# Head norms of a latent-attention layer: two heads' rope parts in one tile

## What was changed

The rope parts of query heads 2p and 2p+1 lie in the lower and upper 64 partitions of one tile, and the key rope is projected twice into both halves. A new helper issues the two halves' products in turn into the two halves of one PSUM bank. The rope squares are added to the first 64 (or last 64) of the nope squares on VectorE, so that one full-height product sums a head. The rotation runs once on the shared key rope (scaled by its gain, before the norm) and once for each pair of query heads: three in place of eight, with a 128-row `rot`. Key heads then take the turned rope times their own reciprocal root.

```diff
-        COS, SIN = HBT[0:ROPE, 0, :], HBT[0:ROPE, 1, :]
+        COS, SIN = HBT[:, 0, :], HBT[:, 1, :]
...
+        def pair_group(pe, g, it, lower, upper):
+
+            pe.wait_ge(proj_taken, it[0] * it[1] + (g - 3))
+            for i, pair in enumerate(zip(lower, upper)):
+                for half, (l, r) in enumerate(pair):
+                    mm = pe.matmul(PS[g % 4][HD * half:HD * half + HD, :], l, r, start=(i == 0), stop=(i == len(lower) - 1))
+            mm.then_inc(proj_done, 1)
...
             for m in range(4):
-                group(pe, LG + GL["lat"] + m, (L, L_GROUPS), channel_products(w, m, HN, width=P if m < 3 else ROPE),
-                      (hn_ready, L * 16 + 3 * KC) if m == 0 else None)
+                if m < 3:
+                    group(pe, LG + GL["lat"] + m, (L, L_GROUPS), channel_products(w, m, HN),
+                          (hn_ready, L * 16 + 3 * KC) if m == 0 else None)
+                else:
+                    cols = channel_products(w, m, HN, width=ROPE)
+                    pair_group(pe, LG + GL["lat"] + m, (L, L_GROUPS), cols, cols)
...
-            for name, c0, width in (("qn", 0, NOPE), ("qr", NOPE, ROPE)):
-                for h in range(MH):
-                    c = h * (NOPE + ROPE) + c0
-                    group(pe, LG + GL[name] + h, gi, [(wq[:, k, c:c + width], QLAT[:, k, :]) for k in range(2)])
+            wqh = wq.rearrange("p k (h c) -> p k h c", c=NOPE + ROPE)
+            for h in range(MH):
+                group(pe, LG + GL["qn"] + h, gi, [(wqh[:, k, h, 0:NOPE], QLAT[:, k, :]) for k in range(2)])
+            for p in range(MH // 2):
+                pair_group(pe, LG + GL["qr"] + p, gi, *([(wqh[:, k, h, NOPE:NOPE + ROPE], QLAT[:, k, :]) for k in range(2)]
+                                                       for h in (2 * p, 2 * p + 1)))
...
+        ROTATED = [KROPE, QR[:, 0, :], QR[:, 1, :]]
+        ROTATE_AT = {0: 0, 2: 1, 4: 2}
+
         def heads_norm_pe(pe, L, beside):
-            def rotate(i):
-                pe.wait_ge(hd_n, L * 8 + (i + 1))
-                if i >= 2:
-                    pe.wait_ge(hd_done, L * 8 + (i - 1))
-                pe.matmul(PS[6 + i % 2][:, :], mask["rot"][0:ROPE, :], head_of(i)[2], start=True, stop=True
-                          ).then_inc(hd_rot, 1)
+            def rotate(x):
+                pe.wait_ge(hd_rope, L * 3 + (x + 1))
+                if x == 2:
+                    pe.wait_ge(hd_done, L * 3 + 1)
+                pe.matmul(PS[6 + x % 2][:, :], mask["rot"], ROTATED[x], start=True, stop=True).then_inc(hd_rot, 1)
...
-                pe.matmul(PS[4 + i % 2][:, :], ones, HEADSQ[:, i % 2, 0, :], start=True, stop=False)
-                pe.matmul(PS[4 + i % 2][:, :], ones[0:ROPE, :], HEADSQ[0:ROPE, i % 2, 1, :], start=False, stop=True).then_inc(hd_ss, 1)
+                pe.matmul(PS[4 + i % 2][:, :], ones, HEADSQ[:, i % 2, :], start=True, stop=True).then_inc(hd_ss, 1)
                 for _ in range(BESIDE):
                     next(beside, None)
-                if i >= 1:
-                    rotate(i - 1)
+                if i in ROTATE_AT:
+                    rotate(ROTATE_AT[i])
                 for _ in range(BESIDE):
                     next(beside, None)
-            rotate(2 * MH - 1)
...
             def squares(i):
-                nope, raw, _, _ = head_of(i)
+                nope, _ = head_of(i)
+                if i in (0, 2):
+                    own(dve.tensor_tensor(QSQ, QR[:, i // 2, :], QR[:, i // 2, :], ALU.mult))
                 if i >= 2:
                     dve.wait_ge(hd_ss, L * 8 + (i - 1))
-                dve.tensor_tensor(HEADSQ[:, i % 2, 0, :], nope, nope, ALU.mult)
-                dve.tensor_tensor(HEADSQ[0:ROPE, i % 2, 1, :], raw, raw, ALU.mult).then_inc(hd_sq, 1)
...
+                at = rope_rows(i) if i < MH else slice(0, ROPE)
+                own(dve.tensor_tensor(HEADSQ[:, i % 2, :], nope, nope, ALU.mult))
+                dve.tensor_tensor(HEADSQ[at, i % 2, :], HEADSQ[at, i % 2, :], QSQ[at] if i < MH else KSQ, ALU.add).then_inc(hd_sq, 1)
...
             dve.wait_ge(proj_taken, L * L_GROUPS + (LG + GL["vm"]))
+            own(dve.tensor_tensor(KSQ, KROPE[0:ROPE, :], KROPE[0:ROPE, :], ALU.mult))
+            dve.tensor_scalar(KROPE, KROPE, vec("gk_rope"), None, ALU.mult).then_inc(hd_rope, 1)
             squares(0)
...
-                dve.scalar_tensor_tensor(rope, raw, vec(g + "_rope")[0:ROPE], r[0:ROPE, :], ALU.mult, ALU.mult).then_inc(hd_n, 1)
-                if i >= 1:
-                    rotate(i - 1)
-            rotate(2 * MH - 1)
+                if i < MH:
+                    ins = dve.scalar_tensor_tensor(QR[at, h // 2, :], QR[at, h // 2, :], vec("gq_rope")[at], r[at], ALU.mult, ALU.mult)
+                else:
+                    if i == MH:
+                        dve.wait_ge(hd_done, L * 3 + 1)
+                    ins = dve.tensor_tensor(KR[at, h // 2, :], KROPE[at, :], r[at], ALU.mult)
+                ins.then_inc(hd_n, 1)
+                if i in (1, 3):
+                    dve.wait_ge(hd_n, L * 8 + (i + 1))
+                    dve.sem_inc(hd_rope, 1)
+                if i in ROTATE_AT:
+                    x = ROTATE_AT[i]
+                    if x:
+                        dve.wait_ge(hd_done, L * 3 + x)
+                    rotate(x)
...
-                    pe.matmul(score(t), QR[:, h, ts_], KR[:, h, 0:n], start=False, stop=True)
+                    pe.matmul(score(t), QR[rope_rows(h), h // 2, ts_], KR[rope_rows(h), h // 2, 0:n], start=False, stop=True)
```

More of the change, by code:

```diff
@@ L56 @@
 B1_GROUPS = 4 + 8 + 4 + 4 + 12 + 4 + 32 + 8 + 4
-L_GROUPS = 4 + 4 + 4 + 4 + 8 + 4 + 4 + 32 + 8 + 2 * FT + 8
-DVE_LAYER = 188
+L_GROUPS = 4 + 4 + 2 + 4 + 4 + 12 + 16 + 16 + 8 + 2 * FT + 8
+DVE_LAYER = 189
 ACT_LAYER = 28
@@ L68, in masks_array @@
     rot = np.zeros((P, P))
-    for m in range(ROPE // 2):
-        rot[m + ROPE // 2, m] = -1.0
-        rot[m, m + ROPE // 2] = 1.0
+    for half in (0, ROPE):
+        for m in range(half, half + ROPE // 2):
+            rot[m + ROPE // 2, m] = -1.0
+            rot[m, m + ROPE // 2] = 1.0
     pc, fc = p % CH, f % CH
@@ L84, in freq_array @@
     inv = (1.0 / (10000.0 ** (np.arange(half, dtype=np.float32) * np.float32(2.0 / ROPE)))).astype(np.float32)
-    return np.concatenate([inv, inv])[:, None]
+    return np.concatenate([inv, inv, inv, inv])[:, None]
 class Own:
@@ L142, in build @@
         SM = sb("SM", [P, 208])
-        FREQ = sb("FREQ", [ROPE, 1])
+        FREQ = sb("FREQ", [P, 1])
         ARENA_N = 21504
@@ L195, in build @@
         hd_ss = sem("hd_ss")
+        hd_rope = sem("hd_rope")
         kd_ready = sem("kd_ready")
@@ L1544, in rope_tables_pool @@
             pool.wait_ge(proj_done, 68)
-            pool.dma_start(COS.bitcast(I32), a["positions_2"].to_broadcast([ROPE, S])).then_inc(pos_in, 16)
+            pool.dma_start(COS.bitcast(I32), a["positions_2"].to_broadcast([P, S])).then_inc(pos_in, 16)
         def rope_tables_dve(dve, own):
@@ L1549, in rope_tables_dve @@
             dve.wait_ge(freq_in, 16)
-            ang, k = TMP[0:ROPE, 0, :], TMP[0:ROPE, 1, :]
+            ang, k = TMP[:, 0, :], TMP[:, 1, :]
             dve.wait_ge(res_added, KC)
@@ L1569, in rope_tables_act @@
             act.activation(COS, COS, ACT.Sin).then_inc(rope_ready, 1)
-        QLAT, KVLAT, KROPE = ar(18944, 2, S), ar(19968, S), ar(20480, S)[0:ROPE, :]
+        QLAT, KVLAT, KROPE = ar(18944, 2, S), ar(19968, S), ar(20480, S)
         SMB = SM[:, 200:204]
@@ L1575, in build @@
         QN, KN, VM = ar(6144, MH, S), ar(8192, MH, S), ar(10240, NT, WA)
-        QR, KR = ar(12288, MH, S)[0:ROPE], ar(14336, MH, S)[0:ROPE]
-        HEADSQ, RTM = ar(16384, 2, 2, S), ar(18432, S)[0:ROPE, :]
+        QR, KR = ar(12288, MH // 2, S), ar(14336, MH // 2, S)
+        HEADSQ, QSQ, KSQ, RTM = ar(16384, 2, S), ar(17408, S), ar(17920, S)[0:ROPE, :], ar(18432, S)
         SPB, ATT = [ar(16384, 1280), ar(17664, 1280)], [ar(18944, 1280), ar(20224, 1280)]
@@ L1597, in build @@
         LG = B1_GROUPS
-        GL = {"lat": 0, "qn": 5, "qr": 9, "kn": 13, "vm": 17, "gate": 32, "branch": 48, "out": 64, "up": 72, "down": 116}
+        GL = {"lat": 0, "qn": 5, "qr": 9, "kn": 11, "vm": 15, "gate": 30, "branch": 46, "out": 62, "up": 70, "down": 114}
         BESIDE = 6
         def sbg(i):
-            return 4 if i == 0 else 20 + i
+            return 4 if i == 0 else 18 + i
         vec = lambda name, i=0: VEC[:, 0, V2[name] + i:V2[name] + i + 1]
@@ L1614, in half @@
             def half(name, r0, c0):
-                pool.dma_start(PACK[r0:r0 + 1, 0, 0:ROPE], lay(L, a[name + "_2"])[:, c0:c0 + ROPE]).then_inc(pack_in, 16)
+                for at in (0, ROPE):
+                    pool.dma_start(PACK[r0:r0 + 1, 0, at:at + ROPE], lay(L, a[name + "_2"])[:, c0:c0 + ROPE]).then_inc(pack_in, 16)
             vrows("g_norm1", V2["g_norm1"], 0, 8)
@@ L1632, in layer_pack_pool @@
```

(48 more changed lines are left out.)

## What the kernel has to compute

```python
u = h @ w_in[l] + b_in[l]
q_lat, kv_lat, k_rope, q_sb, k_sb, v_sb, gate_mla, gate_sb = jnp.split(u, IN_SPLIT_POINTS, axis=-1)
q = (rms_norm(q_lat, g_q_lat[l]) @ w_uq[l]).reshape(b, s, MLA_HEADS, QK_HEAD_DIM)      # 4 heads x (128 + 64)
kv = (rms_norm(kv_lat, g_kv_lat[l]) @ w_ukv[l]).reshape(b, s, MLA_HEADS, QK_NOPE_DIM + V_HEAD_DIM)
k_nope, v_mla = kv[..., :QK_NOPE_DIM], kv[..., QK_NOPE_DIM:]
k_rope_h = jnp.broadcast_to(k_rope[:, :, None, :], (b, s, MLA_HEADS, QK_ROPE_DIM))
k = jnp.concatenate([k_nope, k_rope_h], axis=-1)
q = rms_norm(q, g_q_head[l])
k = rms_norm(k, g_k_head[l])
q = jnp.concatenate([q[..., :QK_NOPE_DIM], rope(q[..., QK_NOPE_DIM:], positions)], axis=-1)
k = jnp.concatenate([k[..., :QK_NOPE_DIM], rope(k[..., QK_NOPE_DIM:], positions)], axis=-1)
y_mla = causal_softmax_attention(q, k, v_mla)
y_sb = stick_breaking_attention(...)                   # from q_sb, k_sb, v_sb
```

## Baseline

| what | value |
|---|---|
| median of 3 runs | 3551.75 us (3551.13 to 3562.22) |
| profiled execution, its own time | 3558.01 us |
| profiled execution, span of the trace | 3556.3 us |
| TensorE matmul busy | 3212.2 us, 90% of the span |
| VectorE busy | 1129.8 us, 32% |
| ScalarE busy | 647.2 us, 18% |
| mean granted TensorE clock | 0.925 |
| head-norm stage of the second layer, 2661.40 to 2770.60 us | 109.20 us, of which TensorE is busy 106.97, VectorE 34.86, ScalarE 18.33; granted clock 1.00 |

### One profiled run, no edit

One profiled execution on the slowest core, in us unless ns is written; L12 is line 12 of the kernel. 1 busy time (PEld: TensorE's weight loads), 2 busy tenths in 40 slices (PEclk: granted clock), 3 DMA queues, 4 the chain that ended last, 5 costly groups with the idle time before them and its releaser, 6 DMA issues.

```text
span 3556.3 us, 31638 instructions
## 1 busy us (share of the span) xinstructions
PE 3212.2 (90%) x12207; PEld 1724.6 (48%) x12207; DVE 1129.8 (32%) x1879; ACT 647.2 (18%) x1152; POOL 188.7 (5%) x228
## 2 busy tenths in 40 slices
PE   5899963786977999978999999999989999999998
PEld 3356442643456778753345444444433544444444
DVE  3434439475771111121331223331013312233310
ACT  1221140310021111113221211110031312111100
POOL 0000001400001111120000000000000000000000
PEclk7955976998988999988999999999999999999999
DMA  6200100176728999972210122222112111122211
GB/s 210 71 0 0 48 1 0 63 267 239 289 115 282 349 348 348 361 248 84 71 45 27 71 71 71 71 71 85 66 39 71 48 48 57 62 71 94 72 65 41
DMA packets 232673, 412.85 MB, mean 116 GB/s; under 512 B 8178, under 2 KB 137758, under 8 KB 232430
## 3 DMA queue, kind: packets, MB, share of 16 engines
q1 hardware_dynamic: 204800, 314.59, 25.5%
q0 software_dynamic: 27232, 95.51, 7.4%
q10 hardware_dynamic: 525, 1.19, 0.1%
HBM read 386.08 MB, written 25.19 MB: 116 GB/s over the span
## 4 chain that ended last, share of the span: by engine, by line
PE 82%; DMA 8%; DVE 4%; issue 3%; ACT 2%; POOL 0%; SPq 0%; ACTq 0%; POOLq 0%; DVEq 0%
PE PSALL L433 50%; PE PSALL L2121 8%; PE PSALL L1474 5%; DMA AR<-idx_rows 4%; PE PSALL L1482 2%; PE PSALL L645 2%; DMA AR<-hn_rows,AR 2%; PE PSALL L664 1%; DMA W<-in_w_branch_b 1%; PE PSALL L403 1%; PE PSALL L1733 1%; PE PSALL L1029 1%; PE PSALL L655 1%; DVE TMP L412 1%; PE PSALL L333 1%
## 5 line engine op out<-in xcount | busy, mean ns | idle before, releaser
L433 PE MATMUL PSALL<-HN,W 128*128 128x512 f32 x2880 | 1270.9, 600 | 48.4 <-DMA W<-in_w_branch_b 31.7
L433 PEld LDWEIGHTS PSALL<-HN,W 128*128 128x128 f32 x2880 | 544.4, 192 | 733.1 <-issue 699.8
L433 PE MATMUL PSALL<-AR,W 128*128 128x512 f32 (+1 forms) x784 | 344.7, 596 | 8.0 <-issue 3.4
L2121 PE MATMUL PSALL<-AR,W 128*128 128x512 f32 x704 | 302.5, 592 | 0.0
L1474 PE MATMUL PSALL<-AR,W 128*128 128x128 f32 x2560 | 291.2, 276 | 6.5 <-DVE AR L1515 6.5
L1474 PEld LDWEIGHTS PSALL<-AR,W 128*128 128x128 f32 x2560 | 288.3, 192 | 9.1 <-issue 9.0
L433 PEld LDWEIGHTS PSALL<-AR,W 128*128 128x128 f32 (+1 forms) x784 | 146.6, 189 | 195.5 <-issue 189.0
L2121 PEld LDWEIGHTS PSALL<-AR,W 128*128 128x128 f32 x704 | 133.8, 190 | 168.4 <-issue 168.4
L2099 DVE TENSOR_SCALAR AR<-AR,VEC 128x512 f32<-128x512 f32 x88 | 42.8, 487 | 390.6 <-ACT AR L2079 390.6
L516 DVE TENSOR_TENSOR H<-H,TMP 128x512 f32<-128x512 f32 x40 | 27.7, 692 | 409.1 <-ACT TMP L501 409.0
L433 PE MATMUL PSALL<-W,HN 128*128 128x512 f32 x320 | 146.1, 609 | 4.4 <-DVE W L987 4.4
(11 more groups left out here) (437 smaller groups left out, 2836.8 us busy)
## 6 DMA issues: line engine op xcount, KB each, us to landing
W<-in_w_up SPq DMA_DIRECT2D x84, 1024.0 KB
W<-in_w_in SPq DMA_DIRECT2D x26, 2048.0 KB
AR<-in_w_ada POOLq DMA_DIRECT2D x24, 2048.0 KB, 8.3
W<-in_w_gate SPq DMA_DIRECT2D x40, 1024.0 KB
W<-in_w_down SPq DMA_DIRECT2D x40, 1024.0 KB
y_rows<-AR SPq DMA_DIRECT2D x40, 512.0 KB, 10.8
AR<-in_ada_w POOLq DMA_DIRECT2D x8, 2048.0 KB, 8.9
W<-in_w_down SPq DMA_DIRECT2D x8, 2048.0 KB
```

The source lines that it names most:

```text
L433: mm = pe.matmul(o, l, r, start=(i == 0), stop=(i == len(products) - 1))
L2121: mm = pe.matmul(PS[g % 4][:, :], w[:, k - k0, m * P:(m + 1) * P], FF[:, k, :], start=(k == 0), stop=(k == FT - 1))
```

## On the chip

The edit saved 1.4% of the run time.

The changed kernel took 3506.44 us (3501.93 to 3511.34) beside 3553.07 us for the kernel before on the same chip: a ratio of 0.9864, interval 0.985 to 0.9878. It is 1.4% faster: 46.6 us between the medians, 43 to 53 us by the interval of the ratio (the ratio isn't the quotient of the two medians). It lies in the stated range (3502 to 3531), close to the stated 3510.

A forecast was written before the change was run, and what follows sets the result against it. TensorE's product chain was taken to bound the head norms; 19.0 - 0.7 + 3.4 = 21.7 us per layer, 43 for two, less a microsecond or two for loads, gave 3510 us, range 3502 to 3531.

The forecast's parts named there:

- the products that fall away: Head norms, per layer: eight rope sums gone from TensorE, 8.4 us; eight rotations replaced by three full-height ones, 5.8 us.
- the time of coming back from each 64-row product: Head norms: 0.2 us extra in six full-height products after a 64-row one; sixteen returns dropped per layer, 3.2 us.
- the shorter wait at the end: End of head norms: TensorE's 2.3 us wait for three VectorE operations shrinks to one ScalarE copy, 0.7; 1.6 us gained.
- The paired projections: Rope projections: if column halves overlap, query rope saves 3.4 us and key rope costs nothing; if not, 0 and 6.9 lost.
- VectorE's five operations before the first sum: Start of head norms: five operations instead of two, ending near 2661.9 with TensorE free at 2661.2; 0.7 us lost.
- the strongest case against: Head norms: no overlap, and VectorE delays each of sixteen heads 2.2 us; 35 us lost against 23 gained, 3564 us; slower 0.03.
- the added small loads: Whole kernel: the change's extra small loads cost a microsecond or two, taken off the 43 us gain for two layers.
- 21.7 us a layer: Likeliest gain per layer with overlapping projections: 19.0 - 0.7 + 3.4; without overlap 11.4, so 3529 us.

## Review

### Why the prediction was right

The main cause: TensorE ran without a gap through the head norms, up to a wait of 2.3 us at their end, and the change took products from it. Of the 48.4 us between the profiled executions before and after, 37.3 lie in the head norms of the two layers, 5.6 in the projections ahead of them and 4.4 in the first scores behind them. With everything else of the old kernel kept and only the rope squares added on VectorE, so that one full-height product sums a head, the kernel took 3535.13 us beside 3558.51, and the norm stage fell from 109.30 to 99.30 us. With five 64-row rotation products a layer put back into the new kernel it took 3524.93 us beside 3558.51 for the old one, a ratio of 0.9907 where the new kernel has 0.9864, and the stage grew from 90.72 to 96.97. The two parts account for 16.25 of the 18.58 us that the norm stage of the second layer lost; most of the rest, 1.6, is the shorter wait at its end (2.30 us, then 0.69).

- The prediction added up the products that fall away, the time of coming back from each 64-row product and the shorter wait at the end, to 19.0 us a layer; 18.58 and 18.73 were measured. Its reading of 0.2 us in a 5.35 us row as the price of coming back from a 64-row product was right: without a product of fewer rows ahead of them or among them, six full-height products took 5.15 us, and a 64-row product put back brought the 5.35 back. The Trainium skill (TensorEngine Tiling (Array Packing), Key Properties) says that changing the tiling mode drains TensorE; this case's trace agrees as far as it shows this: at such a change a weight load starts 0.76 us after the end of the one before, in place of 0.24, and the way back costs about 0.2 us.
- The paired projections, each writing two halves of 64 columns, were expected to overlap. The ground was 64*64 products of an earlier stage, which differed in rows as well as columns, so column halves were left in doubt. They overlap: sixteen key-rope products took 7.04 us, as long as the old kernel's eight, and the query rope's eight took 3.58. Issued one half after the other, the key rope's took 12.23 us and the kernel 3521.38 us beside 3558.51 for the old one, a ratio of 0.9895. The Trainium skill (TensorE: Matmul & The Clock Gate, the table under "Why this matters for your kernels") says that small products whose outputs lie in different partition slices run at the same time; the trace agrees for two halves of 64.
- VectorE's five operations before the first sum, in place of two, were put at 0.7 us of waiting for TensorE; it waited 0.53. The projection stage as a whole was put at 3.4 - 0.7 = 2.7 us shorter and measured 2.72 and 2.91 in the two layers.
- That VectorE, with more waits, would hold TensorE up was the strongest case against. It didn't: with fifteen 0.7 us operations a layer added to the new kernel, the stage took 90.73 us beside 90.72 and the kernel 3509.42 beside 3506.44 (ratios to the old kernel of 0.9862 and 0.9864). VectorE was busy 37.84 us of the 90.73.
- One term was left out: the clock behind the wait at the end. The prediction counted the wait of 2.3 us as 1.6 us to gain, and no more. The old kernel's first scores behind that wait took 6.03 and 7.53 us in the two layers at granted clocks of 0.74 and 0.64 in the stretches around them; the new kernel's took 4.58 at 1.00. That is 4.4 us in all that the forecast left out. With a wait of 2.14 us put back into the new kernel they took 7.44 and 7.59.
- One term was given without a row and was too high: a microsecond or two for the added small loads. No such loss shows: the first layer's latent projection began at 1635.37 us before and 1634.99 after.

So 21.7 us a layer made 43 us, about 42 with the loads taken off, and 46.6 were measured. The stages came out within half a microsecond of their terms. The clock's 4.4 us is about what lies above the forecast, but runs of the new kernel alone spread over 9 us, so the total can't be split to the microsecond.

### What to carry to other kernels

Where TensorE runs without gaps, count its products in the stage, with the extra time that each change of product shape shows in its neighbours; work moved to an engine that has room in the stage cost nothing here (VectorE at 41 of 99 us and at 38 of 91). Two products of half the columns are worth pairing into the two halves of one output if they stand close together in the program. A TensorE wait should be priced with the rows behind it too, since they can run at a lower clock, as the 7.53 us in place of 4.58 did here.

### What the runs showed of the hardware

- Behind a TensorE wait of 2.14 to 2.30 us the granted clock was lower (0.60 to 0.75 over the sixteen passes alone) in all six cases seen: the kernel before, the one with only the sums changed, and the one with the wait put back, two layers each. The passes took 6.0 to 7.6 us. Behind 0.69 us they took 4.58 in seven of eight cases, and 6.28 once, at a granted clock of 0.73. What made that one case different is open.
- Products into the two column halves overlapped even when they were not neighbours, if few passes lay between: four products in the order lower, lower, upper, upper lost nothing (3.63 us beside 3.58 for two such groups), while eight lower and then eight upper overlapped only at the seam.
